# Sharing the relu and square of an FFN between ScalarE and VectorE, with new task orders, in a hybrid decoder block

### What does this kernel compute?

```python
D_MODEL, BATCH, SEQ = 1024, 8, 2048
SB_HEADS, SB_HEAD_DIM, D_FF = 8, 64, 4096

def reference(x, c, w_ada, b_ada, norm1_g, w_in, conv_w, q_norm_g, k_norm_g,
              conv_out_g, attn_out_g, w_out, norm2_g, w_ff1, w_ff2):
    mod = jax.nn.silu(c) @ w_ada + b_ada
    shift1, scale1, gate1, shift2, scale2, gate2 = jnp.split(mod, 6, axis=-1)
    h = modulate(rms_norm(x, norm1_g), shift1, scale1)
    proj = h @ w_in
    b_gate, c_gate, u, q, k, v = jnp.split(proj, IN_SPLITS, axis=-1)
    y_conv = b_gate * causal_depthwise_conv(c_gate * u, conv_w)
    # q, k: rms_norm of each head; then stick-breaking attention, causal:
    # a = exp(log_sigmoid(z) + sum over later keys of log(1 - sigmoid(z)))
    y_attn = stick_breaking_attention(q, k, v)
    mix = jnp.concatenate([rms_norm(y_conv, conv_out_g), rms_norm(y_attn, attn_out_g)], axis=-1)
    x = x + gate1[:, None, :] * (mix @ w_out)
    h2 = modulate(rms_norm(x, norm2_g), shift2, scale2)
    f = jnp.square(jax.nn.relu(h2 @ w_ff1)) @ w_ff2
    return x + gate2[:, None, :] * f
```

### What does the change do?

`F1A` names the groups of steps 0 to 3 that ScalarE evicts whole. It held all eight of each step and now holds the even ones. The odd ones, 16 in all, are evicted by VectorE: a maximum with zero from PSUM into a scratch tile, then a product of that tile with itself into the FFN's input. All three task orders and the bank list are replaced. The branches for `NN` on ScalarE and for `0 in TURN2` are added, and neither is taken, since `NN_ACT` is empty and `TURN2` stays (1, 2, 3). The code of the maximum and the product was there before.

```diff
--- before.py
+++ after.py
@@ -127,7 +127,8 @@
 
 
 ON_ACT = ()
-F1A = (0, 1, 2, 3, 4, 5, 6, 7)
+F1A = (0, 2, 4, 6)
+NN_ACT = ()
 
 
 def eng(x):
@@ -141,6 +142,8 @@
         return "A" if x[1] or "NS" in ON_ACT else "D"
     if k == "F1":
         return "A" if x[1] < 4 and x[2] in F1A else "D"
+    if k == "NN":
+        return "A" if x[1] in NN_ACT else "D"
     return "A" if k in ON_ACT else "D"
 
 
@@ -185,32 +188,32 @@
 
 
 PE_ORDER = (
-    "TAT5AT2Aq4Aq3r2BrBr2BrB3rQVBV3-b.bBabCaTbT3abT3bTaQaV-ba.bcabBQ-ab.dYabBVSabQ-a.C-ba.bcBabaYQ-b.aVbaYbBdabaQ-b.SYaVaBbCQ-b.c-a.BbaCbQ-a.bdaBbQaSbacBba"
-    "AYbCabdT2abT3aT2bTQSabBabAVabaQbacBbaYV-b.d-ab.abCQ-a.baSbBcaV-b.Q-ab.YabBdabVQ-a.bSaBCbcabQabdaBbaSCbYaQ-b.AaBbcQ-a.baBdbTaT2bT3aTSbATQ-ab.aVbaCBbac-"
-    "b.Q-ab.aVbBadbQaSbAabVaYbVaBbQabCabAabcBabQ-a.bdabBC-ab.aQbYac-b.BabSCabQdaBbc-a.bQSabC-a.bBadbc-ab.C-a.SbaAbcabC-ab.d-a.bc-a.bd-ab.aSC-b.SabdabcaObab"
-    "YOSad-ba.bOaObOaObOaObSOabO2aObaObO2abOabAYabN3aN3bN2F-a.bF2abF2-ab.abF2aF-b.aYbGbGbG-a.bGbaG2abGabGbFbF3abF2-ab.FbFbaGbGbaGbGabGbaGbaGabFbGbaFbF-a.bF"
-    "bFbaFbF-a.bFbYG2-ab.bG-ab.G-ab.G-ab.abGabGbGabFbF2baFbFabFbFabFb2YG2-a.GaGb2Gb2O3GO4GOGO14YO24F6OF3OG2F2GF2G2FG2F2GFG2F6G4FGF2GFGFG2F5GF2GFGF2G2FG4F2G"
-    "3FGFGF2GFGF2G4FG2F3GFG2FG2F2G3F2G2F3G3FG2F4GFGFG2F2GF3GFGFGF2GFGFG2FG2F2G3F2G3F2G4F4GF2G2FG2F2GFG10"
+    "AT3AT5q4Aq2Aqr2Br2BrBr2B2QBV2B2b2aVbVbaCTaTbT2aT3bTQV-ab.BabcabYQ-a.bd-a.BbaV-b.aQSbaBbCac-b.YabVabQabBd-a.Q-ba.YbVaBbQ-ab.CYbacbSaBQadBbaSbQaCBbacbAa"
+    "C-b.abYdT2abT3aT3bSQ-a.baBbVAabaQbcabBV-a.bd-a.bC-ab.QaYSbBabcV-aba.Q-ba.YbdabBVabQabCacbSabBQd-ab.aC-b.BabAQSbaYcaBQbaBd-b.aT2bT4aT2AbQ-a.bVabCSabBQ-"
+    "a.bcabaBVbdabASabQaV-b.abVBabQ-a.bCabAac-b.YaBbQ-a.bdaBbaCbSQYbacBabCabQ-ab.daBbcaSbQabCbadaBbabcaC-ba.SbcbaAabCabdabcSabd-a.bC-a.bSad-b.c-a.YbabSdaOb"
+    "aO2bOaObOabO2aObOaObOaObaSObO2ababANYaN2bN2abN3F-a.F-ba.bFaF-b.aFbaFbF2-b.abYaGbGabGbG2-a.bGabGbGbF2abFbFabFbFabFbFabGabGabGabGbabG2bG-ab.GabFbF2baFbF"
+    "2abF2-b.abYG-b.GabG-a.bGbaGbaGabG2bFabF2bFabFbF-a.bF2-b.abGbG2-ab.G-a.G-b2.G-b2.GO10GO14YO5YO19F10G2F2G3FG2F3GFGF3GFG3F2G2F3G4F3G3FGF7G5FG2F2G2F2GF2G2"
+    "FGFGFG2FGF5G4FGF4G2FGFGFG2F3G4F4GFGF3G3F2G3FG5F3G2F2G2FGFGF3GFGFGF2G3F2G2F2G2F2G2FG10"
 )
 ACT_ORDER = (
-    "X3RXRT6Q2BEBQEQ2BQBE2QBEBEBREQuRluBlruElrulurlrurQlurlulruBElruQrlBuElrurluQRrul2rBurluErluQrluBlrEurlulrQrBulEulQruBrluERrlQulruBlrEQulrBurluElrulrul"
...
+    "X3RXRT6Q2BEQBQEBQEQBEQB2EQEB2EulRurlERulrulrurul2QrulruBlruErlQulrBurluElrQurBluElrurlurluQlrBurElRurluQlrBuErul2uQrlurBREQrlBuErul2rQBurlEulrulrulrul"
...
 )
 DVE_ORDER = (
-    "x4A2T2A2t4B4XBXVBXV2XBVx3vxBCTvT7v3VyvDscvc2BvYEyXvSXBvVvsCvDYcyvcsvcBxVYv2EvyBsSvYVvXvCBDvcXcCvBvcExvxvSyBsDvcAcvxYcCBvT2ET6v2Sv2VyBvAsvDcvXYvVc2EXv2"
-    "CBSv2Dc2yxvsBvYVvcxXEvVBXSvCvDc3vBvEyvSsCvBxvYAxvDcBc2v2ETBT6Sv2TAv2VCv2DcycBVvcvsEvBvSAVvYvVv2CBAv2DcvcBvcEysvCvBvYvDc2SBvCcvEvBDvW3ScvWvBcvcCEvDWvWS"
-    "yCvAcWc2vDvWEvcCvc2DvEvSc2CcEv2DSsOvcYv2ScOcyEvO2KfvO2vO2KsOvOvSO2vKOvO2n2OvKvn2YAN3vNv5ysvGvGpvYzG2vpzGv2G2pzvGvpzv2pzv2pzv2G2vGvGvGyGvpvzvpszGv2pzv2"
-    "pzv2pGzv2pzGv2GvGvGyvGvYvpzGvpzGsv2pzv2pzGv2pv2zpGzv2Gv2GO3GyOG2OGO2YO2GO11sOYO4nOnOnO2n2O9nN3On2NOFOFONOFN2nNO2F2OnF3OFOG2nF2GnN2G2N2F2GFGF2GF3GF5G2F"
-    "2GFG2FG4FGFGFG3F2GFGFGF2G2F2G3FGF2GFG2F3GFG2F3GFG3FGFGFG2F2G2F2G2F3G2F5G2FG2FGF4G2F2G2F2GFGF3G5F2G2FG3FGF2GF3G2FG4F3G3F2G2FG10"
+    "x2Ax2AT2A2t4B4XVB2VX3Bx2VxvxBVvT2CT6v2VvysvDYBcv2c2EvyvVBvSXvsCvYyBsvDVcvc2vXBEv2yYVsXvBvxCxXYDScvcvBcExSv2ByvCxDAvscBcCcYv2T2ET5vTvSXvXvVBAXyv2Dscxvc"
+    "Vcv2XEBCvSYv2BDxcvcysvxYcVxEv2BvVvCDScv2cBcyvEvsCAvBSYDv2cBc2vET2BT6vAv2VvCSvfvBDyc3v2VBEvSv2sAVvVv2BCvAvYDc3vBvEyvBsvSCYDv2c2CcvBvEvDcBvSWcvWCWvWvBvc"
+    "vEDcSvyc2WCvWvADWvEcvcSCcWDv2EcCsc2v2SEDcvYvcSvOcyOvO2EOsKvOvO3vOKvO3KvSvO3Kn4vYvAN2vNvNv2F2v2ysF2Yv3GpGzvGpGzvGvGpGzv2pFzv2pFzv2pFzv2FGv3G2yvGvpGzvGp"
+    "Gzv2Gpv2zpFszGvFvpFzv2Fpzv2G2v2G2YvyGv2pGzGvpGzvFvpFzv2pFzv2FpvzvpzGv4G3O2G2OyO2GOGO6sO14YsOYn2O2nOnO3nO6nON2O2N2nO2nF2OFONFNFN2FO2nF2nFnFnGFNFNFN2FG2"
+    "F5G3FGFG3FG2FGF2G3F2G2FGF3G3F2G3FG2F2GF4GFGFG3FGFGFGFG2F2GF3GFGFGF2G2F2GF2G4FG3FGF4GF5GFG5FGFGFGF4GFG3FG2FGFG5F2GFG2F3GFGFGF4GFG4FG10"
 )
 BANKS = (
-    "012345671560234715677072073412565675675675676765565576767656567575757676575776767657576576576766575757567676557576565657575765657676756756756757575656"
...
+    "012345670461235704544641624317757656576576575756776575755675765656767676565677675675756756756767565656757576557576565657575767676565657657657676765657"
...
 )
 
 @@ -524,6 +527,11 @@
         sp.wait_ge(p_z, Z2)
         sp.wait_ge(v_ev, max(VEV[("V", 2, b)] for b in range(4)))
         pair_values(2)
+        if 0 in TURN2:
+            sp.wait_ge(p_fill, last_of(("Q", "V", "C"), (3,)))
+            for b in range(4):
+                sp.wait_ge(v_ev, VEV[("NN", 0, b)])
+                sp.dma_start(out=h2T[0][:, :, b * 128:(b + 1) * 128], in_=xn2[0][:, b, :], transpose=True).then_inc(ld_turn2[0][b], 16)
         sp.wait_ge(p_o, Z30)
         sp.wait_ge(ld_vs[2], 16 * 8)
         pair_values(1)
@@ -541,10 +549,13 @@
         for tbi in range(4):
             sp.wait_ge(v_ev, VEV[("F2", 3, tbi, 1)])
             sp.dma_start(out=out_d[tbi * 128:(tbi + 1) * 128, :], in_=x1[0][tbi]).then_inc(st_out0, 16)
-        for t in TURN2:
+        for t in (1, 2, 3):
             sp.wait_ge(p_o, NB)
             for b in range(4):
-                sp.wait_ge(v_ev, VEV[("NN", t, b)])
+                if eng(("NN", t, b)) == "A":
+                    sp.wait_ge(a_ev, AEV[("NN", t, b)])
+                else:
+                    sp.wait_ge(v_ev, VEV[("NN", t, b)])
                 sp.dma_start(out=h2T[t][:, :, b * 128:(b + 1) * 128], in_=xn2[t][:, b, :], transpose=True).then_inc(ld_turn2[t][b], 16)
         for t in range(1, 4):
             for tbi in range(4):
@@ -603,7 +614,11 @@
         pool.wait_ge(p_fill, max(last_of(("C",), (3,)), FILL[SCS[-1]]))
         pool.wait_ge(v_ev, VEV[("C", 3, 3, 2)])
         w1_load(0, 1, 1)
-        pool.wait_ge(p_fill, FILL[("N", 0, 7)])
+        if 0 in TURN2:
+            for b in range(4):
+                pool.wait_ge(ld_turn2[0][b], 16)
+        else:
+            pool.wait_ge(p_fill, FILL[("N", 0, 7)])
         w2_load(0, 0, 2)
         w2_load(0, 1, 3)
         for q in range(1, 4):
@@ -933,6 +948,15 @@
                 if t > 1:
                     act.wait_ge(a_ev, AEV[("NS", t - 1, tbi)])
                 act.activation(out=junk2[:, tbi, :], in_=x1[t][tbi], func=AF.Square, accum_out=sm(SM_SS2 + 4 * t + tbi), scale=float(D) ** -0.5).then_inc(a_ev, 1)
+            if k == "NN":
+                t, tbi = task[1:]
+                act.wait_ge(a_ev, AEV[("NR", t, tbi // 2)])
+                if t - 1 in TURN2:
+                    act.wait_ge(ld_turn2[t - 1][tbi], 16)
+                else:
+                    act.wait_ge(p_fill, FILL[("N", t - 1, 7)])
+                act.wait_ge(st_out0, 16 * 4)
+                act.activation(out=xn2[t][:, tbi, :], in_=x1[t][tbi], func=AF.Identity, scale=sm(SM_RS2 + 4 * t + tbi)).then_inc(a_ev, 1)
             if k == "NR":
                 t, p = task[1:]
                 e, col = AEV[task], 4 * t + 2 * p
```

More of the change, by code:

```diff
@@ L194 @@
 )
 ACT_ORDER = (
-    "X3RXRT6Q2BEBQEQ2BQBE2QBEBEBREQuRluBlruElrulurlrurQlurlulruBElruQrlBuElrurluQRrul2rBurluErluQrluBlrEurlulrQrBulEulQruBrluERrlQulruBlrEQulrBurluElrulrul"
-    "rulQruBrElulrurlQurlBurlulrulurElrQRurBlEulrulruQrluBlrEulrQuBrlulrEZulQrurlBRurlEurluQlrBuElrQurBlEurlulrulrulruQlrBulrEulrurlQuBlErulrulruQlrulBrulr"
-    "uQElrulrulrBEurQul2ruBlruErlQurluBlruElurQlrBuErlulruQlrBuErlurlZurlrululrulrulrulrulrurlulrulrulrurlurlurlurlulrulrulrulrMurlulrulruMlruN2lNrNurluF2l"
-    "ruFlruFlrFuFrlFuFrululurulrurlu2rZuFuFlF2rluFruF2ulFurulurlurul2urlur2uluFurlFurFuluF2urluFrFuFulrululrurlulrulru2rlurulFuF2urluF2urluFrFuFulrlrK2MK3M"
@@ L200 @@
-    "KZKMKMNKN3F2KMFNF2N2FKFNF2KF2MN2F3NFNF81"
+    "X3RXRT6Q2BEQBQEBQEQBEQB2EQEB2EulRurlERulrulrurul2QrulruBlruErlQulrBurluElrQurBluElrurlurluQlrBurElRurluQlrBuErul2uQrlurBREQrlBuErul2rQBurlEulrulrulrul"
+    "rulrQulrBuRlrEurluQlruBlrEurlulurlQruBruElRlrurlurluQlrBuErlulrurluQrlBuEQrlulruBrluElurQlrBEQurlBuElrurlulrulruQlrBEurQul2ruBlrEulruZlrulrQulrulruBlr"
+    "uElrulruQlrBEurQul2ZrBuErlulQurlBrulruElruQlrBuElrulruQlurlrBuErlulrurlulurlrulrulrulrulrulrurlulrurul2rurlulrulrulrulrulrMurlulruMlruNlrNuNrlNurlurlF"
@@ L201 @@
+    "urlulrFurlFulFururlurulurluru3lFruluFruluFruluFrul3rurluruZurulurluruFulurlFurFuluFrululrulurlurlru2rluruFluFruluruFluFru2lrlrK5M2ZKMK2MKN4F3K2FNF2MN3"
+    "F4KMF2NF2N2F2NF80"
 )
 DVE_ORDER = (
-    "x4A2T2A2t4B4XBXVBXV2XBVx3vxBCTvT7v3VyvDscvc2BvYEyXvSXBvVvsCvDYcyvcsvcBxVYv2EvyBsSvYVvXvCBDvcXcCvBvcExvxvSyBsDvcAcvxYcCBvT2ET6v2Sv2VyBvAsvDcvXYvVc2EXv2"
-    "CBSv2Dc2yxvsBvYVvcxXEvVBXSvCvDc3vBvEyvSsCvBxvYAxvDcBc2v2ETBT6Sv2TAv2VCv2DcycBVvcvsEvBvSAVvYvVv2CBAv2DcvcBvcEysvCvBvYvDc2SBvCcvEvBDvW3ScvWvBcvcCEvDWvWS"
@@ L208 @@
 )
 BANKS = (
```

(8 more changed lines are left out.)

### What does the profiler show before the change?

One profiled execution on the slowest core, in us unless ns is written; L12 is line 12 of the kernel. 1 busy time (PEld: TensorE's weight loads), 2 busy tenths in 40 slices (PEclk: granted clock), 3 DMA queues, 4 the chain that ended last, 5 costly groups with the idle time before them and its releaser, 6 DMA issues.

```text
span 961.5 us, 18356 instructions; the slowest of 8 cores (960.1 to 961.5 us)
## 1 busy us (share of the span) xinstructions
PE 912.4 (95%) x4984; PEld 399.5 (42%) x4984; DVE 679.4 (71%) x1017; ACT 553.9 (58%) x797; POOL 28.2 (3%) x56
## 2 busy tenths in 40 slices
PE   1499999999999999999999999999999999999998
PEld 1235444444444434343333334444444444444443
DVE  1168778787657999939798898876366565446677
ACT  3178889999899898997788862452211111111020
POOL 4000000000000000000000000000000000000000
PEclk9999999999999999999999999999999999999999
DMA  8998014102542371267747547417634154100023
GB/s 176 172 215 193 24 29 94 34 2 45 110 96 37 111 149 50 45 114 130 124 75 113 81 114 263 78 34 117 107 62 67 22 88 63 26 1 1 23 93 149
DMA packets 30238, 84.80 MB, mean 88 GB/s; under 512 B 14784, under 2 KB 16448, under 8 KB 24512
## 3 DMA queue, kind: packets, MB, share of 16 engines
q0 software_dynamic: 7488, 50.33, 31.6%
q1 hardware_dynamic: 22656, 33.28, 11.1%
HBM read 118.73 MB, written 8.39 MB: 132 GB/s over the span
## 4 chain that ended last, share of the span: by engine, by line
PE 88%; DMA 4%; issue 2%; DVE 2%; ACT 2%; POOL 0%; DVEq 0%; ACTq 0%; SPq 0%; another core or an unknown queue 0%; POOLq 0%
PE ps L806 23%; PE ps L791 21%; PE ps L727 9%; PE ps L771 6%; PE ps L697 5%; PE ps L823 5%; PE ps L817 4%; PE ps L860 4%; PE ps L841 4%; DMA arena<-w_ada 4%; PE ps L714 3%; PE ps L864 1%; DMA arena<-x 1%; ACT arena L988 1%; PE ps L704 1%
## 5 line engine op out<-in xcount | busy, mean ns | idle before, releaser
L806 PE MATMUL ps<-arena 128*128 128x512 bf16 x1024 | 234.4, 379 | 2.4 <-ACT arena L967 2.0
L791 PE MATMUL ps<-arena 128*128 128x512 bf16 x1024 | 234.5, 379 | 0.8 <-issue 0.7
L974 ACT ACTIVATE arena<-ps 128x512 f32<-128x512 f32 x96 | 57.2, 597 | 243.3 <-PE ps L791 166.8
L1228 DVE TENSOR_TENSOR arena<-arena 128x1024 bf16<-128x1024 f32 (+3 forms) x160 | 167.8, 1060 | 34.7 <-ACT arena L1008 33.9
L988 ACT ACTIVATE arena<-ps 128x1024 f32<-128x1024 f32 (+3 forms) x160 | 143.6, 897 | 21.1 <-PE ps L864 13.3
L806 PEld LDWEIGHTS ps<-arena 128*128 128x128 bf16 x1024 | 98.5, 98 | 121.5 <-issue 6.9
L791 PEld LDWEIGHTS ps<-arena 128*128 128x128 bf16 x1024 | 98.1, 98 | 121.3 <-issue 7.6
L1008 ACT ACTIVATE arena<-ps 128x1024 f32<-128x1024 f32 (+3 forms) x142 | 124.8, 879 | 26.8 <-PE ps L823 25.5
L1001 ACT ACTIVATE arena<-arena 128x1024 bf16<-128x1024 f32 (+3 forms) x142 | 129.8, 916 | 5.8 <-DVE arena L1220 1.1
L1188 DVE TENSOR_TENSOR arena<-arena 128x512 bf16<-128x512 f32 x96 | 64.9, 688 | 78.8 <-ACT arena L974 67.0
L1195 DVE TENSOR_TENSOR arena<-ps,arena 128x512 f32<-128x512 f32 x128 | 88.4, 691 | 38.2 <-PE ps L806 30.1
(11 more groups left out here) (97 smaller groups left out, 693.6 us busy)
## 6 DMA issues: line engine op xcount, KB each, us to landing
arena<-w_ff POOLq DMA_DIRECT2D x28, 1024.0 KB, 15.9
arena<-w_ada POOLq DMA_DIRECT2D x12, 1024.0 KB, 11.4
arena<-x SPq DMA_DIRECT2D x16, 512.0 KB, 8.8
out<-arena SPq DMA_DIRECT2D x15, 512.0 KB, 2.6
arena<-x SPq DMA_DIRECT2D x3, 2048.0 KB, 10.3
arena<-w_in POOLq DMA_DIRECT2D x4, 1024.0 KB, 57.3
arena<-w_out SPq DMA_DIRECT2D x8, 512.0 KB, 6.1
arena<-w_in POOLq DMA_DIRECT2D x4, 512.0 KB, 29.5
```

The costliest lines, as they stand in the source:

```text
L791: last = pe.matmul(bank(BANK[g]), lhsT=ring[base + h][:, kc % 4, ffc * 128:(ffc + 1) * 128], rhs=h2T[t][:, kc, :], start=kc == 0, stop=kc ...
L806: last = pe.matmul(bank(BANK[g]), lhsT=gT[s % 2][:, ffc, tbi * 128:(tbi + 1) * 128], rhs=ring[base + 2 + h][:, ffc % 4, fh * 512:(fh + 1) ...
L1228: dve.tensor_tensor(out=a_v[A_SLOT[m]][:, :, qlo:512], in0=u_v[U_AT[m]][:, :, qlo:512], in1=r_v[R_AT[n]][:, :, qlo:512], op=ALU.mult).then ...
```

### How fast was the old version?

| | before |
|---|---|
| time, median of 3 runs | 964.51 us (964.38 to 966.21) |
| the profiled execution | 963.01 us, span of its slowest core 961.5 us |
| TensorE (PE) busy | 912.4 us (95%) |
| VectorE (DVE) busy | 679.4 us (71%) |
| ScalarE (ACT) busy | 553.9 us (58%) |
| wait of PE for the first normed input (L678, ended by DVE L1029) | 18.9 us |
| relu of a group in PSUM, ScalarE (L965), mean | 600 ns |
| square of a group, ScalarE (L967), mean | 597 ns |
| product of a `G`, VectorE, from PSUM (L1195), mean | 691 ns |
| square of a group of steps 4 to 15, VectorE (L1188), mean | 688 ns |
| eight 512-column projection matmuls in the chain that ended last (L697) | 1.73 us, 216 ns each |
| granted TensorE clock | 1.00 on seven cores, 0.999 on one |

### What was predicted before the run?

TensorE was taken as the bound, busy 912.4 of 961.5 us, so only its idle time could move. Gains of 1.0 us at the head and 2.5 in the mixed stretch, less 3.0 lost, gave 964.0 us, range 959.0 to 968.5.

### What happened to the run time?

Change in run time: +0.74%.

The changed kernel takes 973.03 us (median; 971.93 to 973.61), the kernel before beside it 965.77 us (964.38 to 966.56): a ratio of 1.0074, 95% interval 1.0063 to 1.0085. It is slower by 7.3 us. One more execution of 1044.87 us, in which one die (four cores) ran much longer than the other, is left out; and where two runs further down are read on four cores alone, the other die of their chip was about 10 us longer in every execution, and the slowest of the four cores takes 962.6 us before (median of six executions).

A forecast was written before the change was run, and what follows sets the result against it.

The forecast's parts named there:

- the stretch of the squares: Mixed stretch, 410 to 570 us, first query tile's FFN groups evicted between attention blocks: 2.5 us gained, 3.0 us lost.
- the head: Kernel's start, early projections put ahead of the modulation weights they stood behind: 1.0 us gained, 1.7 us at most.
- gives back 2.0 us of waits for ScalarE: Mixed stretch: moving 16 relu and square pairs off ScalarE returns TensorE's 2.0 us of waits for its squares.
- costs 3 us of new waits for VectorE: Mixed stretch: VectorE, nearly full after 430 us, makes TensorE wait in short pieces, 3 us in sum, eating the gain.
- VectorE's slack ahead of 430 us: Before 430 us: slack takes four pairs; the other 12, 16.5 us, fill what was left unless attention starts earlier there.
- second halves of the weights may come late: Head: late second halves of the projection weights are why only 1 us of at most 1.7 us is counted.
- The named way to slower: Mixed stretch: saturated VectorE stretches the attention chain by some 4 us, about 968 us; chance of slower 0.29.

### Why was the prediction wrong?

The main cause of the 7.3 us is not the engine that squares, but the new task orders outside the stretch of the squares. TensorE stands at single places where one task of VectorE's or ScalarE's queue comes too late: up to 2.8 us, by core, for a first output projection whose residual was loaded 12 us later than before, 1.6 us for the last square of attention's output, 1.1 us for one relu, and more at the head. Around these waits the clock falls at times. When each core's progress is laid against the work of TensorE that is done, in single profiled executions, the median core loses 2.4 us at the first output projections, 2.2 us at the last sums of squares of attention's output, 1.1 us in the later FFN and 0.9 us at the head, and 0.6 us in small pieces, and it gains 0.8 us where the squares are shared.

- **Forecast: 964.0 us, and 968.5 us at the most.** Measured: 973.03 us against 965.77 us, ratio 1.0074 (1.0063 to 1.0085). Wrong in sign and size, and outside the range.
- **Step that failed: the sum had two places only, the head and the stretch of the squares.** All three engines' orders were replaced from end to end, and I priced the rest at nothing. By work done against time about 6 of the 7 us lie there. With the last tasks of the output weights moved forward, the residual's loads left at 349.3 instead of 357.2 us and the 2.6 us wait was gone; but the moved tasks delayed an attention product by 1.3 us, and the kernel took 971.74 us, ratio 1.0064, which is not told from the 1.0074. With these tasks, the last square of attention's output and the head all mended, both waits were gone and the ratio to before was 1.0054 (1.0037 to 1.0070). In the mean of the eight cores, which varies less, the loss fell from about 6.0 to 4.7 us. So the places are shown; most of what they cost was found, and not won back.
- **Step: sharing the squares gives back 2.0 us of waits for ScalarE and costs 3 us of new waits for VectorE.** The first half held: that wait is gone. The second was too dear: from 430 to 570 us VectorE was busy for 131.4 of 140 us, and TensorE waited for it for 1.0 us in sum, and for 0.9 us more at 571.6 us, for the last of the moved squares. As I had left open, work moved into VectorE's slack ahead of 430 us, where it was busy for 11.6 instead of 5.4 us. By work done the stretch gained 0.8 us.
- **That the waits are the orders' doing was shown from both sides.** With the same 16 pairs moved in the old orders, TensorE had no wait over 0.4 us from 600 us on and lost nothing at the output projections. With the new orders and the squares back on ScalarE, the waits for the output projection (2.0 us), for the last square of attention's output (1.6 us) and for the late relu (0.8 us) were all there. Both kernels were slow in the stretch of the squares itself: the first took 982.65 us against 965.54 us, as TensorE waited four times, 8.2 us in sum, for the last square of a step, and the clock was 0.5 behind some of these waits; the second took 981.88 us against 963.38 us. With the even groups moved in the old orders instead, the wait for the last square was 0.9 us and the loss 7.3 us, read on the four cores of one die. All these placings were simple, not searched; what the best order for either split would take stays open.
- **Step: the head gains 1 us, since early projections run inside a wait.** They did, but a gap follows them and the clock drops as unbroken work begins: eight matmuls took 3.57 us where they take 1.89 us at full clock. With only those projections moved the kernel took 965.48 us against 965.54 us: gain and loss cancel. The gain of 1 us was counted without this fall of the clock. The warning that second halves of the weights may come late came true with one wait of 1.5 us. The piece of weights put ahead of the first transposes, with two norms behind its eviction, I had not priced. The changed kernel with the old head took 972.43 us, ratio 1.0071 instead of 1.0074: the whole head is worth about 1 us by work done, and by the time not more than its noise.
- **The named way to slower, VectorE saturated in the mixed stretch at 968 us, was the wrong mechanism.** In the changed kernel TensorE hardly waits for VectorE there, and with the same squares in the old orders VectorE was busy for 123.7 of the 140 us, as before: the wait was for the place of one square in its queue.

The Trainium skill, page "Perfetto Trace Analysis", section "Per-engine timelines", calls the execution queues of ScalarE, VectorE and GpSimd strict FIFO, that is, first in, first out. The trace agrees: VectorE stood idle from 373.2 to 376.8 us at an eviction that lacked its residual, with other tasks in its queue.

### What carries over to other kernels?

When the order of an in-order queue is replaced, price every task that releases a load or that another engine needs next, and not only the tasks that changed engine: a small task 12 us late let TensorE stand for 2.6 us, more than the 0.8 us that sharing the squares gained. Expect to get back less than a wait's length when it is mended, since the time goes in part to the next wait: with the residual's wait of 2.6 us gone the median time was 1.3 us less. Work moved to another engine must come with a place in its queue; the last item of a batch that the next matmul needs should stand first in line. And compare single executions only after looking at the spread between executions: two profiles laid side by side made a head of 1 us look like 4.4 us.

### What did the runs show of the hardware?

Filling a wait of TensorE with early work need not pay, even if the wait itself does not move. Before, TensorE did nothing from about 29 to 39 us and then had a clock of 1.00 from 42 us on; with projections at 31 to 36 us and a wait of 3.4 us behind them it had 1.00 early, 0.50 from 42 to 48 and 0.68 from 48 to 54 us, and the kernel took the same time. The same wait can leave the clock up or not: in the kernel with only the squares moved every core waited four times for the last square, 8.2 to 8.6 us in sum, and the clock fell behind one to four of these waits.

The Trainium skill, page "TensorE: Matmul & The Clock Gate", section "Wait — 56ns, not 53.3ns?", gives start-to-start times of 426.7 ns at 1.2 GHz and 215.7 ns at 2.4 GHz for 512 columns; an estimate from that page for eight of them is 3.4 and 1.7 us. The trace agrees within 0.2 us: from the first start to the last end eight such matmuls took 3.57 us at the low level and 1.89 us at the high one.
